# Adding up the expert results of the second layer in four PSUM banks by matmuls with a matrix of gates

**Profiler page.** The page is one execution under the profiler, slowest core; times in us unless marked ns, Lnnn a source line. Parts: engine busy times, 40 slices in busy tenths (PEclk is TensorE's granted clock), DMA queues, the critical chain, the costliest instruction groups (busy, mean ns, idle before and its releaser), DMA issues. The chain is left out here.

```text
span 1776.8 us, 34027 instructions
## 1 busy us (share of the span) xinstructions
PE 1317.4 (74%) x13500; PEld 833.5 (47%) x13501; DVE 607.8 (34%) x1528; ACT 405.1 (23%) x755; POOL 110.0 (6%) x136
## 2 busy tenths in 40 slices
PE   4899997795866666999983698976586676666653
PEld 2577885573433333555552576645442333322222
DVE  1877517754111110211213786098410111111111
ACT  2311114413211111222223323152121221111111
POOL 1000000000000000000002006000000000000001
PEclk9999999898999888999997799997797998878786
DMA  9585217135699999999954554252479999999995
GB/s 361 202 285 200 95 48 284 43 150 237 262 418 421 419 419 419 419 415 419 418 210 155 192 190 142 97 235 98 190 314 416 419 418 420 421 419 420 419 420 195
DMA packets 117367, 520.72 MB, mean 293 GB/s; under 512 B 17813, under 2 KB 18190, under 8 KB 100926
## 3 DMA queue, kind: packets, MB, share of 16 engines
q1 hardware_dynamic: 103266, 502.77, 70.5%
q0 software_dynamic: 13840, 17.11, 3.0%
q10 hardware_dynamic: 204, 0.07, 0.0%
HBM read 499.74 MB, written 20.06 MB: 293 GB/s over the span
## 5 line engine op out<-in xcount | busy, mean ns | idle before, releaser
L1236 PE MATMUL bank<-arena 128*32 128x256 f32 x5184 | 370.5, 441 | 217.3 <-DMA arena<-in_e_w_gu_dram 197.3
L1236 PEld LDWEIGHTS bank<-arena 128*32 128x32 f32 x5184 | 182.7, 123 | 394.2 <-DMA arena<-in_e_w_gu_dram 236.4
L1290 DVE TENSOR_TENSOR arena<-arena,bank 128x128 f32<-128x128 f32 x81 | 23.3, 288 | 701.8 <-ACT arena L1309 701.8
L249 PE MATMUL bank<-place_r 128*128 128x512 f32 x512 | 207.3, 405 | 14.1 <-DVE place_r L244 9.8
L250 PE MATMUL bank<-place_r 128*128 128x512 f32 x512 | 203.1, 397 | 0.0
L251 PE MATMUL bank<-place_r 128*128 128x512 f32 x512 | 202.9, 396 | 0.0
L1248 PE MATMUL bank<-arena 128*32 128x256 f32 x2592 | 159.7, 388 | 20.0 <-issue 19.5
L1218 PE MATMUL bank<-S,arena 128*32 128x256 f32 x2096 | 141.8, 408 | 11.5 <-DVE arena L1275 11.5
L1309 ACT ACTIVATE arena<-bank 128x128 f32<-128x128 f32 x81 | 22.4, 277 | 424.4 <-PE bank L1236 424.4
L249 PEld LDWEIGHTS bank<-place_r 128*128 128x128 f32 x512 | 98.3, 192 | 44.5 <-issue 11.4
L1248 PEld LDWEIGHTS bank<-arena 128*32 128x32 f32 x2592 | 81.7, 111 | 73.5 <-issue 34.4
(11 more groups left out here) (259 smaller groups left out, 1223.7 us busy)
## 6 DMA issues: line engine op xcount, KB each, us to landing
arena<-in_e_w_gu_dram SPq DMA_DIRECT2D x128, 2048.0 KB, 31.1
arena<-in_e_w_dn_dram SPq DMA_DIRECT2D x64, 2048.0 KB, 34.6
arena<-in_ada_w_dram SPq DMA_DIRECT2D x24, 2048.0 KB, 7.9
arena<-in_m_w_in_dram SPq DMA_DIRECT2D x8, 2048.0 KB, 8.4
arena<-in_d_w_in_dram SPq DMA_DIRECT2D x6, 2048.0 KB, 7.9
ys<-arena POOLq DMA_DIRECT2D x81, 128.0 KB, 7.6
ys<-S SPq DMA_DIRECT2D x1, 8192.0 KB, 33.9
arena<-in_m_w_out_dram SPq DMA_DIRECT2D x2, 2048.0 KB, 11.7
```

The costliest lines, as they stand in the source:

```text
L249: pe.matmul(to, lh, rl, start=start, stop=False)
L1236: last = pe.matmul(bank[1][32 * q:32 * q + 32, 0:256], lhs, w[:, :, q * P:(q + 1) * P], start=(k == 0), stop=(k == KT - 1), skip_group_che ...
```

**Old kernel.**

| | us |
|---|---|
| median of 3 runs | 1779.48 |
| lowest and highest run | 1775.43, 2036.81 |
| the profiled execution's own time | 1778.53 |
| its span | 1776.8 |
| PE busy (all layers) | 1317.4 (74%) |
| DVE busy | 607.8 (34%) |
| ACT busy | 405.1 (23%) |

**Reference program.**

```python
    gate = (gp_top * jax.nn.softmax(e_val, axis=-1)).reshape(-1)
    ...
        g_, u_ = jnp.split(xb @ w_gu[e], 2, axis=-1)
        return (jax.nn.silu(g_) * u_) @ w_dn[e]
    ...
    y = y.reshape(cap, -1) * gate_buf[:, None].astype(y.dtype)
    return jax.ops.segment_sum(y, tok_buf, num_segments=n_tok)
...
            xl = xl + mod[5] * y.reshape(b_, t_, d_)
```

**Patch.** The second layer gets a phase of its own for the experts, and its combine phase is gone. Four PSUM banks (4 to 7), one for each column quarter, are cleared by one matmul each and hold the sums for all 256 tokens throughout. For every block VectorE builds a matrix of gates (each token's gate where the token is in the block, zero elsewhere), TensorE turns it together with the token rows of the next block, and eight matmuls (two token tiles by four quarters, each over 32 partitions) add the evicted result of the block before into the banks. They stand between the gather and the turn of the hidden values. The result has one buffer in place of four, the copy of turned columns takes 512 columns of PSUM in place of 256, and the gather writes to bank 3. Nothing is stored to ys and GpSimd does nothing here. The modulation rows of the end are made in the router phase. After the last block VectorE multiplies each bank by its modulation columns and adds it to X, and SyncE stores each quarter of the columns.

```diff
-    def gate_rows(pe, act, layer, part, streams, mm, ev):
+    def gate_rows(pe, act, layer, part, streams, mm, ev, first=0):
 
         if pe is not None:
             for si, s in enumerate(streams):
                 for hf in range(2):
                     for k in range(4):
-                        last = pe.matmul(bank[2 * si + hf][:, k * P:(k + 1) * P],
+                        last = pe.matmul(bank[first + 2 * si + hf][:, k * P:(k + 1) * P],
                                          bc(modT[:, layer, 8 * part + 4 * hf + k, s:s + 1], [P, P]), ident[:], start=True, stop=True)
                     last.then_inc(mm, 1)
         if act is not None:
             for si, s in enumerate(streams):
                 for hf in range(2):
                     act.wait_ge(mm, 2 * si + hf + 1)
-                    act.activation(G[:, s, hf * HALF:(hf + 1) * HALF], bank[2 * si + hf][:], ACT.Copy).then_inc(ev, 1)
+                    act.activation(G[:, s, hf * HALF:(hf + 1) * HALF], bank[first + 2 * si + hf][:], ACT.Copy).then_inc(ev, 1)
...
+        gate_mm, gate_copied = sem(f"route{layer}_gate_mm"), sem(f"route{layer}_gate")
...
+                if layer:
+                    pe.wait_ge(re, 4)
+                    gate_rows(pe, None, layer, 5, [1], gate_mm, gate_copied, first=6)
...
+                if layer:
+                    gate_rows(None, act, layer, 5, [1], gate_mm, gate_copied, first=6)
...
+    def experts_summed(layer, tiles):
+        nt = len(tiles)
+        a0 = PLACE["x"]
+        xg, xT, shareT = region(a0, 256), region(a0 + 256, 256), region(a0 + 512, nt * P)
+        columns_to = region(a0 + 256, 256 + nt * P)
+        sg, av, aT = (region(a0 + 768 + i * P, P) for i in range(3))
+        yb = region(a0 + 1152, 256)
+        both = region(a0 + 1408, 2, nt * B)
+        pick = region(a0 + 1536, nt, B)
+        gated = region(a0 + 1600, 2, nt, B)
+        share = region(a0 + 1728, nt, 4, B)
+        key_gated = region(a0 + 1984, 2, nt)
+        key = slot_key[:, :, 0:nt]
+        rows = [S1[:, 0, :], S1[:, 1, :]]
+        tmp = [MASK[:, b, :].rearrange("p (j n) -> p j n", j=nt) for b in range(2)]
...
+            @block.sync
+            def _(sp):
...
+                for q in range(4):
+                    cols = slice(256 * q, 256 * q + 256)
+                    sp.wait_ge(added, q + 1)
+                    sp.dma_start(out[0].rearrange("(t p) d -> p t d", p=P)[:, :, cols], X[:, 2:4, cols]).then_inc(stored, 16)
+                sp.wait_ge(stored, 64)
+            @block.tensor
+            def _(pe):
+                def gather(t):
+                    pe.wait_ge(oh, t + 1)
+                    for j in range(nt):
+                        for q in range(4):
+                            last = pe.matmul(bank[3][32 * q:32 * q + 32, 256:512], pick[:, j, :], rows[j][:, q * 256:(q + 1) * 256],
+                                             start=(j == 0), stop=(j == nt - 1), skip_group_check=True)
+                    last.then_inc(gath, 1)
+                def turn(t, share_too):
+                    pe.wait_ge(xg_c, t + 1)
+                    for hf in range(2):
+                        last = pe.transpose(bank[0][:, hf * P:(hf + 1) * P], xg[:, hf * P:(hf + 1) * P], ident[:])
+                    if share_too:
+                        pe.wait_ge(share_ready, t)
+                        for j in range(nt):
+                            last = pe.matmul(bank[0][:, 256 + j * P:256 + (j + 1) * P], share[:, j].rearrange("p a n -> p (a n)"), ident[:],
+                                             start=True, stop=True)
+                    last.then_inc(xt_t, 1)
+                def add_up():
+                    for j in range(nt):
+                        for q in range(4):
+                            part = slice(32 * q, 32 * q + 32)
+                            last = pe.matmul(bank[4 + q][:, j * 256:(j + 1) * 256], shareT[part, j * P:(j + 1) * P], yb[part, :],
+                                             start=False, stop=True, skip_group_check=True)
+                    return last
+                def one_block(t, s, i):
+                    pe.wait_ge(xt_c, t + 1)
+                    for k in range(KT):
+                        if k % (KT // 2) == 0:
+                            pe.wait_ge(gu_loaded[s][2 * k // KT], (i + layer * N_OF[s] + 1) * 16)
+                        w = gu_w[s][:, k, :].rearrange("p (h n) -> p h n", h=2)
+                        lhs = xT[:, (k % 2) * P + (k // 2) * B:(k % 2) * P + (k // 2) * B + B]
+                        for q in range(4):
+                            last = pe.matmul(bank[1][32 * q:32 * q + 32, 0:256], lhs, w[:, :, q * P:(q + 1) * P],
+                                             start=(k == 0), stop=(k == KT - 1), skip_group_check=True)
+                    last.then_inc(gu_mm, 1)
+                    pe.wait_ge(yc, t + 1)
+                    gather(t + 1)
+                    add_up()
+                    pe.wait_ge(a_, t + 1)
+                    pe.transpose(bank[2][:, 0:P], av, ident[:]).then_inc(at_t, 1)
+                    turn(t + 1, True)
+                    pe.wait_ge(at_c, t + 1)
+                    pe.wait_ge(dn_loaded[s], (i + layer * N_OF[s] + 1) * 16)
+                    for f in range(DE // P):
+                        for q in range(4):
+                            last = pe.matmul(bank[3][32 * q:32 * q + 32, 0:256], aT[:, f * B:(f + 1) * B],
+                                             dn_w[s][:, f, q * 256:(q + 1) * 256], start=(f == 0), stop=(f == DE // P - 1),
+                                             skip_group_check=True)
+                    last.then_inc(dn_mm, 1)
+                def expert(e, s, i):
+                    nb, t0 = blocks_of(pe, e)
+                    with pe.Fori(0, nb) as j:
+                        one_block(t0 + j, s, i)
+                gather(0)
+                for q in range(4):
+                    pe.matmul(bank[4 + q][:], bc(ident[0:1, 1:2], [1, P]), bc(ones[0:1, 0:1], [1, HALF]), start=True, stop=True)
+                turn(0, False)
+                with pe.Fori(0, NE // 3) as i:
+                    for s in range(3):
+                        expert(i * 3 + s, s, i)
+                for s in range(NE % 3):
+                    expert(NE // 3 * 3 + s, s, NE // 3)
+                n = total(pe)
+                pe.wait_ge(xt_c, n + 1)
+                pe.wait_ge(yc, n + 1)
+                add_up().then_inc(summed, 1)
+            @block.vector
+            def _(dve):
+                def one_hot(t):
+                    dve.wait_ge(kd, t + 1)
+                    dve.tensor_tensor(both.rearrange("p o (t n) -> p o t n", t=nt), bc(key.unsqueeze(3), [P, 2, nt, B]),
+                                      bc(iof[:, 0:B].unsqueeze(1).unsqueeze(1), [P, 2, nt, B]), ALU.is_equal).then_inc(picked, 1)
+                    dve.wait_ge(picked, t + 1)
+                    dve.tensor_scalar(key, key, float(B), None, ALU.add).then_inc(kd, 1)
+                    dve.tensor_tensor(pick.rearrange("p t n -> p (t n)"), both[:, 0, :], both[:, 1, :], ALU.add).then_inc(oh, 1)
+                def shares(t):
+                    dve.wait_ge(gated_key, t + 1)
+                    for o in range(2):
+                        for j in range(nt):
+                            dve.tensor_scalar(gated[:, o, j, :], iof[:, 0:B], key_gated[:, o, j:j + 1], gat[:, o, j:j + 1],
+                                              ALU.is_equal, ALU.mult).then_inc(gated_ready, 1)
+                    dve.wait_ge(gated_ready, 2 * nt * (t + 1))
+                    dve.tensor_scalar(key_gated, key_gated, float(B), None, ALU.add).then_inc(gated_key, 1)
+                    dve.tensor_tensor(share, bc(gated[:, 0].unsqueeze(2), [P, nt, 4, B]), bc(gated[:, 1].unsqueeze(2), [P, nt, 4, B]), ALU.add).then_inc(share_ready, 1)
+                dve.tensor_scalar(av[:, 0:1], eps[:], 1.0, None, ALU.mult).then_inc(kd, 1)
+                dve.memset(shareT, 0.0)
+                dve.tensor_copy(key_gated, key).then_inc(gated_key, 1)
+                n = total(dve)
+                dve.wait_ge(gated_key, 1)
+                one_hot(0)
+                dve.wait_ge(xt_t, 1)
+                dve.tensor_copy(xT, bank[0][:, 0:256]).then_inc(xt_c, 1)
+                dve.wait_ge(gath, 1)
+                one_hot(1)
+                with dve.Fori(0, n) as t:
+                    shares(t)
+                    dve.wait_ge(si_, t + 1)
+                    dve.tensor_tensor(av, sg, bank[1][:, P:2 * P], ALU.mult).then_inc(a_, 1)
+                    dve.wait_ge(at_t, t + 1)
+                    dve.tensor_copy(aT, bank[2][:, 0:P]).then_inc(at_c, 1)
+                    dve.wait_ge(xt_t, t + 2)
+                    dve.tensor_copy(columns_to, bank[0][:]).then_inc(xt_c, 1)
+                    dve.wait_ge(gath, t + 2)
+                    one_hot(t + 2)
+                dve.wait_ge(summed, 1)
+                for q in range(4):
```

(59 more changed lines are left out.)

**Estimate beforehand.** The prediction took weight transfers to bound the kernel where the change acts. Stores 10 us plus tail 14 us less a 0.5 us later start gave 23.5 us, so 1779.5 became 1756 us, range 1747 to 1765 us.

**After the run.** Faster: a run takes 1.5% less time than it did.

The changed kernel took 1751.65 us (median of 4 runs, 1748.67 to 1754.68) against 1779.72 us for the kernel before. The ratio is 0.985, with a 95% interval of 0.9818 to 0.9883: faster, clear of noise, and within 2%. One of the four runs of the kernel before, 2036.81 us, was a slow one, and the ratio leaves it out.

The account below looks back on a forecast made before the run.

Parts of the forecast that it names:

- What bounds the stage: Second layer's expert stage: weight transfers saturate the DMA engines at 416 GB/s, so work added to a block is nearly all hidden.
- The stores: Second layer's expert stage: 32 stores of 128 KB, 4.2 MB, leave the saturated DMA engines, saving 10 us at 416 GB/s.
- The tail: From the last down projection's eviction to the last addition: 7 for 22.5 us, less 1.2 us added ahead, saving 14 us.
- The piece behind the last eviction: End of kernel: eviction 0.4 us, summing 1 us, eight 512-column vector operations 5.6 us; 7 us in place of 22.5.
- The work ahead of it: Last block: one summing group of eight matmuls ahead of the hidden turn and two more turns, adding about 1.2 us.
- The start: Start of the second layer's expert stage: some 0.5 us later, for a cleared tile and gate rows in the router.
- The router: Router ahead of the expert stage: gate rows added there, counted with a cleared tile in the 0.5 us lost.
- The rival: Expert stage: non-overlapping summing (3.4 us) and throttled clock make 16 us blocks, TensorE sets pace, about 1800 us; no separate chance.

**Why the prediction was right, and what its sum hid.**

The measured time, 1751.65 us, lies inside the forecast range of 1747 to 1765 us, the kernel is faster and within 2%. The sum behind it was 23.5 us. Its three terms were all mis-sized, in both directions, and nearly cancelled, which was luck.

The main cause of the gain is twofold. The stage that the weight transfers set, from the issue of the second layer's first weight refill to the start of the last 32 gate and up matmuls, became 14.1 us shorter (445.3 to 431.2 us), because 33 stores of 128 KB no longer share saturated DMA engines. And the tail from the last weights to the end became 15.4 us shorter (34.0 to 18.6 us), because landing, barrier, gathers and 1024-column vector work gave way to one summing group and 512-column work. About 6.5 us of this was given back at the start of the stage.

- **What bounds the stage.** The prediction said that the weights set the pace and that more work per block would be hidden. That held: the DMA share is 1.01 before and after, and with the summing matmuls left out of the blocks the stage was 431.2 us, as with them.
- **The stores, forecast at 10 us.** They cost 14.1 us. With the stores alone put back into the changed kernel the stage was 445.3 us again, as before the change, and the kernel took 1765.63 us, 14.0 us more than without them. The term took bytes over the mean rate (4.2 MB at 416 GB/s). That was the step that failed: bytes explain 10.4 us. The stores' packets took about 12.9 us of all 16 engines (2.9% of 445.3 us), and the weights' packets about 2 us more than without stores. With each store split into two of half the columns, the same bytes cost 5.4 us more still, in one run. Why a stored byte costs more than a loaded one is not settled.
- **The tail, forecast at 14 us.** It gave 15.4 us. With the stores put back into the loop this stretch stayed 18.6 us, so its gain is not theirs; it is read from the traces. The piece behind the last eviction was forecast as 7 in place of 22.5 us and came as 7.1. The work ahead of it was forecast to grow by 1.2 us and grew by 0.46: from the last 32 gate and up matmuls to the eviction 7.96 us before, 8.42 us after. Within that the summing cost more and other pieces less than forecast: the turn of the hidden values came 1.37 us later after their product (1.78 against 0.41 us), but from the turn to the start of the down matmuls it took 0.93 us in place of 1.63, and from there to the eviction 2.00 in place of 2.21. With the summing left out of the blocks the turn came only 0.5 us sooner, as the gather ahead of it then ran slower (1.95 against 1.38 us). The last output landed 0.45 us sooner after the last addition (3.06 against 3.51 us).
- **The start, forecast at 0.5 us lost.** This term had no measured row behind it and was wrong by 6 us. The prediction counted a cleared tile in SBUF and missed the four matmuls that clear the banks. They took 7.19 us of TensorE ahead of the first turn, in a stretch with a mean granted clock of 0.56 (1276.2 to 1292 us), so the first block came 5.9 us later after its gather, while the DMA engines stood idle (share 0.06). From the block table to the first refill it was 14.5 us before and 21.0 us after. With the clearing done by VectorE during the gather, it was 16.0 us, the stage stayed 431.2 us, and the kernel took 1743.19 us.
- **The router, forecast with the start.** The added modulation rows cost nothing there. From the logits' copy to the block table it was 11.27 us before (1271.77 to 1283.04) and 10.01 us after (1266.19 to 1276.20); five further kernels with the same router had 9.74 to 10.01 us. The matmuls behind the wait got quicker, as the lines below show.
- **The rival, about 1800 us.** It had TensorE set the pace of the stage, and needed summing matmuls that do not overlap (3.4 us) and a block of 16 us. A group took 1.15 us and TensorE was busy for 308 of 436 us.

The terms as measured are 14.1 for the stage, 15.4 for the tail, -6.5 for the start and 1.3 for the router, 24.2 us together against a forecast of 23.5. The profiled pair differs by 29.8 us, and 5.6 us of that is drift ahead of the change, in code that both kernels share. The medians differ by 28 us; of that no stretch explains the 4 us beyond the terms; drift is the likely reason and is not shown. So the centre was near because an underrated store and an overlooked clearing stood against each other. Without the clearing on TensorE the kernel took 1743.19 us, below the range.

**What to carry to other kernels.**

Where weights saturate the DMA engines, count each small store of the loop as time on them, by its bytes and then some: here 33 stores of 128 KB took 14.1 us, 36% more than the 10.4 us of their bytes at the stage's 417 GB/s. Work hidden in the steady state is not hidden at the start: ask of each one-time instruction whether the first refill waits behind it, and place it on an engine that is idle there. Add up a forecast by stretches between landmarks that both kernels have, and check each term alone, as two wrong terms can give the right total.

**What the runs showed that was not expected.**

Work put into a wait can speed up what follows. In the router, the small matmuls behind VectorE's selection, first the kernel before (timeline):

```profile
1278.81 0.69 PE L1048 MATMUL bank<-MASK,before 128*128 128x64 f32 x2 [4.38 <-DVE MASK L1110]
1279.30 0.64 PE L1049 MATMUL bank<-MASK,ones 128*128 128x64 f32 x2
1279.86 1.06 PE L1051 MATMUL bank<-ones,MASK 128*32 128x128 f32 x4
```

And the kernel after, where the modulation rows fill most of the same wait:

```profile
1270.80 2.05 PE L904 MATMUL bank<-ident,modT 128*128 128x128 f32 x16 [1.34 <-ACT S L1070]
...
1273.49 0.43 PE L1052 MATMUL bank<-MASK,before 128*128 128x64 f32 x2 [0.64 <-DVE MASK L1116]
1273.76 0.39 PE L1053 MATMUL bank<-MASK,ones 128*128 128x64 f32 x2
1274.08 0.62 PE L1055 MATMUL bank<-ones,MASK 128*32 128x128 f32 x4
```

The granted clock of these stretches is 0.50 (1278.8 to 1283 us before, after 4.38 us without work) and 1.00 (1270.8 to 1276.2 us after, with TensorE at work until 0.64 us ahead), that is 1.2 and 2.4 GHz. The Trainium skill ("TensorE: Matmul & The Clock Gate", section "What's actually happening") says that the slow clock is the default and that activity releases it; these rows agree. With the clearing of the banks moved to VectorE the first 64 gate and up matmuls took 6.48 us (clock 0.55) in place of 5.53 (0.65), but that is no clean second case: with the clearing matmuls in place they took 5.53 to 6.18 us in the other kernels, and 5.04 us in the kernel before, which had none.

A store that is slow to land can reach TensorE over two engines. With each block's result stored as two DMAs of 64 partitions (1788.86 us, one run), ScalarE's wait for a buffer (213.7 us in all) held back its SiLU, that VectorE's product, and that TensorE's turn (113.4 us), although nobody reads the stored rows.
